# Normalised copy moved into the a norm, extra ones products, and a reordered start and routing in a two-layer decoder kernel

**Trace summary.** One profiled execution on the slowest core, in us unless ns is written; L12 is line 12 of the kernel. 1 busy time (PEld: TensorE's weight loads), 2 busy tenths in 40 slices (PEclk: granted clock), 3 DMA queues, 4 the chain that ended last, 5 costly groups with the idle time before them and its releaser, 6 DMA issues.

```text
span 1559.5 us, 20899 instructions
## 1 busy us (share of the span) xinstructions
PE 1511.3 (97%) x8023; PEld 1303.9 (84%) x8023; DVE 1250.4 (80%) x1316; ACT 936.8 (60%) x772; POOL 65.2 (4%) x81
## 2 busy tenths in 40 slices
PE   8999999999898899999999999999999999999997
PEld 7968999999796678888888888888888888887886
DVE  5976655544597699898989899888899888889885
ACT  5414433344351377777777777767777776776773
POOL 3402000000021000000000000000000000000000
PEclk9999999999999899999999999999999999999999
DMA  9616444454241479999979999989999998998980
GB/s 340 147 37 216 163 162 164 163 185 164 82 112 39 162 272 374 375 355 375 372 280 377 366 365 383 367 297 364 378 362 362 374 356 308 376 373 320 370 340 31
DMA packets 65319, 429.19 MB, mean 275 GB/s; under 512 B 9168, under 2 KB 13200, under 8 KB 13776
## 3 DMA queue, kind: packets, MB, share of 16 engines
q1 hardware_dynamic: 60320, 424.67, 73.1%
q0 software_dynamic: 1984, 2.10, 0.9%
q10 hardware_dynamic: 2928, 1.18, 0.3%
HBM read 425.55 MB, written 2.37 MB: 274 GB/s over the span
## 4 chain that ended last, share of the span: by engine, by line
issue 66%; PE 23%; DVE 9%; ACT 1%; POOL 1%; DMA 0%; ACTq 0%; DVEq 0%; POOLq 0%
PE bank L504 18%; PE bank L621 2%; DVE work L1387 2%; DVE w_lo L1172 2%; PE bank L485 1%; POOL rstd_tok L1776 1%; PE bank L477 1%; DVE work L1206 1%; ACT w_hi L950 0%; PE bank L494 0%; DVE h L1202 0%; DVE r L1282 0%; DVE r L1230 0%; PE bank L524 0%; DVE work L1290 0%
## 5 line engine op out<-in xcount | busy, mean ns | idle before, releaser
L1710 DVE TENSOR_TENSOR w_lo<-ring,w_hi 128x2048 fp32r<-128x2048 f32 x320 | 730.8, 2289 | 94.8 <-ACT w_hi L1108 94.1
L1108 ACT ACTIVATE w_hi<-ring 128x2048 fp32r<-128x2048 f32 x320 | 613.1, 1918 | 175.5 <-PE bank L791 175.4
L791 PE MATMUL bank<-w_hi,x_hi 128*128 128x512 f32 x896 | 355.1, 396 | 1.9 <-DVE w_lo L1710 1.6
L791 PE MATMUL bank<-w_hi,x_lo 128*128 128x512 f32 x896 | 349.4, 390 | 0.0
L791 PE MATMUL bank<-w_lo,x_hi 128*128 128x512 f32 x896 | 348.7, 389 | 0.0
L504 PE MATMUL bank<-x_hi,w_hi 128*128 128x290 f32 x688 | 207.5, 302 | 3.6 <-DVE x_lo L1183 3.6
L504 PE MATMUL bank<-x_lo,w_hi 128*128 128x290 f32 x688 | 205.5, 299 | 0.0
L504 PE MATMUL bank<-x_hi,w_lo 128*128 128x290 f32 x688 | 205.0, 298 | 0.0
L791 PEld LDWEIGHTS bank<-w_hi,x_hi 128*128 128x128 f32 x896 | 168.3, 188 | 37.8 <-issue 3.3
L791 PEld LDWEIGHTS bank<-w_hi,x_lo 128*128 128x128 f32 x896 | 168.2, 188 | 36.1
L791 PEld LDWEIGHTS bank<-w_lo,x_hi 128*128 128x128 f32 x896 | 168.4, 188 | 33.0
(11 more groups left out here) (248 smaller groups left out, 1852.7 us busy)
## 6 DMA issues: line engine op xcount, KB each, us to landing
ring<-in_w_e_gate SPq DMA_DIRECT2D x112, 1024.0 KB, 6.6
ring<-in_w_e_up SPq DMA_DIRECT2D x112, 1024.0 KB, 6.5
ring<-in_w_e_down SPq DMA_DIRECT2D x112, 1024.0 KB, 6.5
ring<-in_w_in SPq DMA_DIRECT2D x16, 1024.0 KB, 6.0
ring<-in_w_ff_gate SPq DMA_DIRECT2D x14, 1024.0 KB, 5.1
ring<-in_w_ff_up SPq DMA_DIRECT2D x14, 1024.0 KB, 5.0
ring<-in_w_ff_down SPq DMA_DIRECT2D x14, 1024.0 KB, 4.9
ring<-in_w_out SPq DMA_DIRECT2D x8, 1024.0 KB, 7.4
```

The costliest lines, as they stand in the source:

```text
L791: ins = mm(out, x, w[slot][:, columns], start=(first and n == 0), stop=(last and n == 2), skip_group_check=True)
L1108: A(w_hi[(CUT0 + p) % SPLIT][:, :], ring[(START + p) % SLOTS][:, :], ACT.Copy).then_inc(hi_done, 1)
L1710: V.tensor_tensor(w_lo[(CUT0 + p) % SPLIT][:, :], ring[(START + p) % SLOTS][:, :], w_hi[(CUT0 + p) % SPLIT][:, :].bitcast(F32), ALU.subtra ...
```

**Timings so far.**

| what | value |
|---|---|
| time, median of 3 runs | 1563.43 us (1562.70 to 1563.61) |
| the profiled execution | 1561.24 us, its span 1559.5 us |
| PE busy | 1511.3 us, 97% of the span |
| DVE busy | 1250.4 us, 80% |
| ACT busy | 936.8 us, 60% |
| mean granted TensorE clock | 0.992 |

**Reference program.**

```python
h = layer_norm(x)
for i in range(2):
    z = h @ w_in[i]                                   # 1024 -> 2048, four mixers
    y_a = silu(layer_norm(conv31(a_val * sigmoid(a_gate))))
    y_b = gelu(b_u) * (tril(w_s) @ layer_norm(gelu(b_v)) + b_s)
    y_c = c_b * conv3(c_c * c_x)
    y_d = (trailing_mean(d_in) - d_in) @ w_pool * scale
    h = layer_norm(ALPHA * h + concat(y_a, y_b, y_c, y_d) @ w_out[i])
    f = dense_swiglu(h) if i == 0 else top2_of_8_experts(h)
    h = layer_norm(ALPHA * h + f)
```

**Patch.**

- `finish` and `normalise`, which write the normalised `h` for `in` and `ffn0`, move from the early mixer to the a norm, with semaphores of their own; the sample products of layer 1 then lie in `h`.
- For the three deferred norms VectorE adds six of the eight blocks of squares to block 0 (`sum_squares`), and TensorE makes two ones products in place of eight. The cut that stood ahead of the variance now follows the root.
- At the start VectorE adds blocks 4 to 7 of the input, and the mean's ones products are five.
- The second chunk of the first projection goes by passes over all blocks (`z_first_chunk`), with the variance and the root between them; block 4 goes by passes too.
- `keep_warm` makes ones products into unused columns at eight places in the code, 79 in all.
- In a mixer, taps, scalings and cuts stand in a new order.
- At the routing the first selection is made after two of six low token parts.

The waits on `ln_xn` and `ln_out` use the new count `OUT_AT` everywhere.

```diff
@@ -205,9 +207,8 @@
         diag_s = sq_s.rearrange("p b t -> p (b t)")[:, 0:TT * P].rearrange("p (t n) -> p t n", t=TT)
 
         n_prod = DEC_BATCH * DEC_SEQ * TAPS_A
-        r_flat = r[:, :, :].rearrange("p k t -> p (k t)")
-        prod_s = [r_flat[:, b * n_prod:(b + 1) * n_prod].rearrange("p (s l t) -> p s l t", s=DEC_BATCH, l=DEC_SEQ)
-                  for b in range(MB)]
+        prod_s = [[v[:, :, :].rearrange("p k t -> p (k t)")[:, b * n_prod:(b + 1) * n_prod]
+                   .rearrange("p (s l t) -> p s l t", s=DEC_BATCH, l=DEC_SEQ) for b in range(MB)] for v in (r, h)]
 
         act_d = work[:, :].rearrange("p (f t) -> p f t", f=FB)
         gate_w, up_at = part(ybuf, 0, 2, TC)
...
@@ -462,6 +464,11 @@
         @block.tensor
         def _(pe):
             mm = nc.tensor.matmul
+
+            def keep_warm(b, n):
+
+                for _ in range(n):
+                    mm(bank[b][:, 384:512], ones[:, :], ones[:, :], start=True, stop=True)
 
             def ln_sums(name, x, sq, ready):
 
@@ -469,22 +476,37 @@
                 summed = name in SUMMED
                 if summed:
                     use = SUMMED.index(name)
+                    if name == "ffn0":
+                        pe.wait_ge(r_ready, KB + 1)
+                        keep_warm(6, 6)
                     pe.wait_ge(r_summed, (KB - 1) * (use + 1))
                     mm(bank[MEAN_BANK[name]][:, 0:TOKENS], ones[:, :], r_sums[use], start=True, stop=False)
                 left = D_ORDER[7] if name[:3] == "mix" else KB - 1
-                for b in [left] if summed else range(nb):
+                for b in [left] if summed else range(KB // 2) if name == "in" else range(nb):
                     ready(b)
                     last = mm(bank[MEAN_BANK[name]][:, 0:TOKENS], ones[:, :], x[:, b, :],
                               start=(b == 0 and not summed), stop=(b == nb - 1 or summed))
+                if name == "in":
+                    keep_warm(7, 8)
+                    pe.wait_ge(x_summed, KB // 2 - 1)
+                    last = mm(bank[MEAN_BANK[name]][:, 0:TOKENS], ones[:, :], sq[:, 0, :], start=False, stop=True)
                 last.then_inc(ln_mean, 1)
+                if name in ("in", "mix0", "ffn0"):
+                    keep_warm(4, 8)
                 yield
+                if name == "ffn1":
+                    keep_warm(1, 4)
                 if MEAN_BANK[name] == 7:
                     pe.wait_ge(ln_xc, LN_AT[name] + nb)
-                for b in range(nb):
+                if name in DEFERRED:
+                    pe.wait_ge(sq_summed, (KB - 2) * (DEFERRED.index(name) + 1))
+                for b in (0, KB - 1) if name in DEFERRED else range(nb):
                     pe.wait_ge(ln_sq, LN_AT[name] + b + 1)
                     last = mm(bank[7][:, 0:TOKENS], ones[:, :], sq[:, b, :], start=(b == 0), stop=(b == nb - 1))
                 last.then_inc(ln_var, 1)
                 yield
+                if name == "ffn1":
+                    keep_warm(1, 7)
 
                 pe.wait_ge(ln_rs, n + 1)
                 if name == "in":
...
@@ -504,40 +526,46 @@
                     ins = mm(out, w, x, start=(first and n == 0), stop=(last and n == 2), skip_group_check=True)
                 return ins
 
+            def z_first_chunk(c0, i, norm=None):
+
+                c = c0 + i
+                slot = cut_no(c) % SPLIT
+                w_slots = {"hi": w_hi[slot], "lo": w_lo[slot]}
+                x_parts = {"hi": x_hi, "lo": x_lo}
+                order = (("hi", "hi"), ("lo", "hi"), ("hi", "lo")) if i == 0 else (("hi", "hi"), ("hi", "lo"), ("lo", "hi"))
+                for turn, (w, x) in enumerate(order):
+                    if w == "lo":
+                        if norm is not None:
+                            next(norm)
+                        pe.wait_ge(lo_done, cut_no(c) + 1)
+                    elif turn == 0:
+                        pe.wait_ge(hi_done, cut_no(c) + 1)
+                    for k in range(KB):
+                        if i == 0 and turn == 0:
+                            pe.wait_ge(in_hi_done, in_cuts("in") + k + 1)
+                        if i == 0 and x == "lo":
+                            pe.wait_ge(in_lo_done, in_cuts("in") + k + 1)
+                        for n in range(FPC * i, FPC * (i + 1)):
+                            at = k * FPC * P + Z_BLOCKS[n] % FPC * P
+                            last = mm(bank[n][:, 0:TC], w_slots[w][:, at:at + P], x_parts[x][:, k, 0:TC],
+                                      start=(turn == 0 and k == 0), stop=(turn == 2 and k == KB - 1),
+                                      skip_group_check=True)
+                            if turn == 2 and k == KB - 1:
+                                last.then_inc(z_ready, 1)
+
             def z_first(layer, c0, norm):
 
                 if layer == 0:
-                    slot = cut_no(c0) % SPLIT
                     pe.wait_ge(bias_lo, 1)
-                    for turn, (w, x) in enumerate(((w_hi, x_hi), (w_lo, x_hi), (w_hi, x_lo))):
-                        if turn == 0:
-                            pe.wait_ge(hi_done, cut_no(c0) + 1)
-                        if turn == 1:
-                            pe.wait_ge(lo_done, cut_no(c0) + 1)
-                        for k in range(KB):
-                            if turn == 0:
-                                pe.wait_ge(in_hi_done, in_cuts("in") + k + 1)
-                            if turn == 2:
-                                pe.wait_ge(in_lo_done, in_cuts("in") + k + 1)
-                            for n in range(FPC):
-                                at = k * FPC * P + Z_BLOCKS[n] % FPC * P
-                                last = mm(bank[n][:, 0:TC], w[slot][:, at:at + P], x[:, k, 0:TC],
-                                          start=(turn == 0 and k == 0), stop=(turn == 2 and k == KB - 1),
-                                          skip_group_check=True)
-                                if turn == 2 and k == KB - 1:
-                                    last.then_inc(z_ready, 1)
+                    z_first_chunk(c0, 0)
+                    z_first_chunk(c0, 1, norm)
                     next(norm)
-                    z_block(layer, 2, c0)
-                    next(norm)
-                    z_block(layer, 3, c0)
                     return
                 n_first = 4
                 pe.wait_ge(lo_done, cut_no(c0) + n_first // FPC)
                 pe.wait_ge(bias_lo, DEFERRED.index("ffn0") + 1)
                 for k in range(KB):
-                    if k == 5:
-                        next(norm)
-                    if k == 7:
+                    if k == 6:
                         next(norm)
                     pe.wait_ge(in_lo_done, in_cuts("ffn0") + k + 1)
                     for n in range(n_first):
@@ -545,9 +573,20 @@
                                        x_hi[:, k, 0:TC], x_lo[:, k, 0:TC], k == 0, k == KB - 1)
                         if k == KB - 1:
                             last.then_inc(z_ready, 1)
+                next(norm)
 
             def z_block(layer, n, c0):
 
+                if layer == 0 and n == 4:
+                    c = c0 + n // FPC
+                    slot, at = cut_no(c) % SPLIT, Z_BLOCKS[n] % FPC * P
+                    for turn, (w, x) in enumerate(((w_hi, x_hi), (w_hi, x_lo), (w_lo, x_hi))):
+                        pe.wait_ge(lo_done if turn == 2 else hi_done, cut_no(c) + 1)
+                        for k in range(KB):
+                            last = mm(bank[n][:, 0:TC], w[slot][:, k * FPC * P + at:k * FPC * P + at + P], x[:, k, 0:TC],
+                                      start=(turn == 0 and k == 0), stop=(turn == 2 and k == KB - 1), skip_group_check=True)
+                    last.then_inc(z_ready, 1)
+                    return
                 if n % FPC == 0:
                     pe.wait_ge(lo_done, cut_no(c0 + n // FPC) + 1)
                 if n >= 6:
...
@@ -752,6 +791,7 @@
                 for k in range(4 * half, 4 * half + 4):
                     last = turn_tokens(2, k)
                 last.then_inc(h_turned, 1)
+            keep_warm(0, 12)
             pe.wait_ge(chosen_ready, 1)
             all_chosen = chosen.rearrange("p t e -> p (t e)")
             mm(bank[1][:, 0:24], before[:, :], all_chosen[:, 0:24], start=True, stop=False, skip_group_check=True)
@@ -762,12 +802,14 @@
                 last = mm(bank[0][:, 300:308], ones[:, :], chosen[:, s, :], start=(s == 0), stop=(s == TT - 1))
             last.then_inc(counts_ready, 1)
 
-            def gather_pair(p, q):
+            def gather_pair(p, q, first=False):
 
                 pe.wait_ge(sel_ready, p + 1)
                 for k in range(2 * q, 2 * q + 2):
                     for t in range(TT):
                         for rows in (h_tok_hi, h_tok_lo):
+                            if first and k % 4 == 0 and rows is h_tok_lo:
+                                pe.wait_ge(h_tok_lo_done, 6 if k else t + 2)
```

(149 more changed lines are left out.)

**Forecast.** TensorE was taken to bound the kernel as a whole, but not the parts touched: VectorE fills the mixers, TensorE waits at norms and routing. Terms of 7, 1.5, 5 and 3.5 us sum to 17: 1563.4 becomes 1546 us, range 1538 to 1555.

**Outcome.** The edit saved 0.92% of the run time.

| what | before | after |
|---|---|---|
| time, median of 4 runs each on one chip | 1563.52 us (1562.70 to 1565.11) | 1549.09 us (1548.75 to 1549.67) |
| ratio | | 0.9908, 95% interval 0.9896 to 0.9921 |
| the profiled execution | 1561.24 us, its span 1559.5 us | 1549.07 us, its span 1547.1 us |
| mean granted TensorE clock | 0.992 | 0.995 |

The kernel is faster by 14.4 us. The two spans that can be laid side by side differ by 12.4 us: the profiled execution of before was 2.3 us quicker than the median of its timed runs, so some 2 us of the gain lie outside the traces.

What follows compares the result with a forecast made beforehand.

Steps and rivals of the forecast that it cites:

- the largest term: The first mixer with its start: 7 us to be gained in all.
- two others: The norm before the dense part, net 1.5 us, and the norm before the second mixer with that mixer, net 5 us.
- the rival: The 79 ones products stand ahead of ready data, some 0.25 us each, cuts late: 1568 us; chance of slower 0.04.
- The first mixer with its start: Copy moves to the a norm, six of eight squares' products leave, second chunk runs beside the variance chain: 7 us.
- The norm before the dense part: 3.0 us of products leave, but the next chunk's low part waits behind the variance, 1.5 us: net 1.5 us.
- The norm before the second mixer and that mixer: Fuller clock worth about 2 us; products and copy 3.0 us each, half counted as VectorE's chain limits: net 5 us.
- The routing: Selection ahead of four of six low token parts, gather at fuller clock, partly held back by twelve ones products: 3.5 us.
- The experts: The stretch after the routing; the prediction's sum had no term for it.

**Why the time fell by 14 us, and where the prediction missed.**

**The main cause.** The three deferred layer norms (`in` at the input, `mix0` before the dense part, `ffn0` before the second mixer) were bound by TensorE, and the change took three of every four of their squares' products away from it: 16 passes in 4.04 us became 4 in 1.13. With those products put back alone the kernel took 1558.05 us, 9.0 us more than the changed kernel's 1549.09, and its span grew by 8.7 us, of the 12.4 us that the change had brought. Two more parts are needed beside it. With the ones products (products with a matrix of ones into unused columns, which keep TensorE busy) taken out alone the kernel took 1551.98 us (2.9 us more; the span of its profiled execution, the slowest of four, was 5.3 us longer), since TensorE then ran at clock 0.50 to 0.59 behind its waits at the start and at the norms. With the normalised copy put back among the taps (VectorE's steps of the convolution) it took 1555.44 us (6.4 us more; span 5.0 us longer), since VectorE has no free time there and has some in the a norm.

The three add up to 19.0 us of span (18.2 by the medians) and the change brought 12.4 (14.4), so they do not simply add, or the rest of it costs time. At two norms they plainly do not add. From the first residual to the kept root (the norm's scale, copied by VectorE) the norm before the dense part took 26.03 us before and 24.71 after, but 27.65 with the squares' products put back and 26.30 without the ones products. The norm before the second mixer took 27.85 and 23.76, and 26.60 and 27.39 in those two. Taken away one at a time the two parts are worth 4.5 and 6.5 us there, and the norms gained 1.3 and 4.1. At the first of these two norms neither brings anything without the other. VectorE's additions and a cut that now waits for the root work against them; these were not undone by themselves, so how much each costs stays open.

What else held the gain down: the clock lost behind the new wait for the last tap, 1.7 us in each mixer, as ones products in that wait showed (0.7 of it is a loss against the kernel before, which took 16.96 us from the last tap to the first residual at full clock); the order of ScalarE's first operations, some 0.7 us (as the first cut put ahead showed); and 1.3 us in the experts, which go with the clock behind one wait.

**The total: inside its range, in part by luck.** 1546 us was forecast, in a range of 1538 to 1555, with faster at 0.91; 1549.09 was measured. In the traces the largest term came 4.7 us short and two others brought 2.8 us more than forecast, and some 2 us of the measured gain lie in no trace. Of the rival, that the 79 ones products would stand in front of ready data and make it 1568 us, only a small part came: the 22 of the routing cost 0.9 us in the traces and 2.5 by the medians, those at the start and at the three deferred norms paid, and the 11 of the last norm changed nothing (1014.1 us from the first expert product to the end with and without them).

**The first mixer with its start, "7 us in all": this step failed.** It gave 2.3 us. The work that it took off was sized rightly (3.03 us of copy, 2.9 us of products), and two things that it had not counted ate it.

- *The start got no earlier.* The estimate had the second chunk of projection weights run beside the variance chain. But two of that chunk's three passes stand in TensorE's order ahead of the variance's products, which began at 25.03 us in place of 20.44. VectorE's additions of the squares, for which these products also wait, ended only at 24.60. ScalarE's first cut moved behind two scaled blocks and began at 11.55 in place of 9.08. A shorter root (0.85 us in place of 2.75) and the shorter products made up for most, and the root was copied at 30.08 us in place of 29.30; three other traces with the same start had it at 29.16 to 29.98.
- *The lead was lost again behind the b gate*, the step on VectorE, among the taps, that closes the b mixer, the second of four. The gate came 5.34 us earlier, but 2.4 us of that was work put off: 28 tap steps (11.17 us) follow it, where 22 (8.79 us) did. TensorE had finished all else and waited 4.1 us for the last tap, then was granted 0.67 of the clock. From the last tap to the first residual took 17.64 us, against 16.96 before. With ones products in that wait it took 15.95 us.

The forecast had looked at when the wait before the gate would end, and not at what the same engines would wait for next.

**The norm before the dense part, 1.5 us: 2.5.** The 3.0 us of products left the path nearly whole (2.9 us in the run that put them back). The ones products, in no term here, held the clock at this norm: with them taken out 1.6 us were lost. If the two add, 4.5 us stand on one side and 2.5 came, so 2.0 us and not 1.5 worked against them; whether that is the low part waiting behind the variance, as forecast, no run shows. Of the 2.5 us, 1.3 came at the norm and 1.2 in the dense part behind it.

**The norm before the second mixer and that mixer, 5 us: 6.8.** Right in mechanism, each part too small. The ones products gave 3.6 us at the norm and not 2, because without them the low clock held for longer than the 5 us put down: 0.63, 0.50 and 0.59 in three stretches of 4 us, which makes some 10 us at the lower level. The squares gave 2.8 and the copy 3.9 (0.9 of it by a longer low clock behind the last tap), where 1.5 each had been put down because VectorE's own chain would limit; it did not. These are 10.3 us where 6.8 came: at the norm the first two do not add, as said above, and in the mixer stood again the wait for the last tap with its low clock (0.62), which was in no term.

**The routing, 3.5 us: 2.2.** The selection did come ahead of the low token parts and its wait of 3.88 us is gone, and the gather ran at full clock. The ones products ahead of the positions were named as a brake but given no size: positions for which the choice had been made at about 521.2 us waited for them to 523.08. Without the routing's ones products the stretch was 0.9 us shorter (and the kernel 2.5 us faster by the medians).

**The experts, 0: they took back 1.3 us.** In both traces TensorE waits once for 2.4 us for the low part of an expert's output, late in the experts. In the 60 us around that place the granted clock was 0.97 after and 1.00 before. All eight traces of before, after and the experiments have this wait: the six with 0.97 took 1014.1 us from the first expert product to the end, the two with 1.00 took 1012.7 and 1012.9. The change does not touch this, and it is left open why the same wait costs the clock in some traces and not in others.

**What to carry to other kernels.**

Find the engine that bounds each norm or hand-over before moving work: the squares' products were worth their full 2.9 us wherever TensorE held the chain, and the copy was worth 2 to 4 us only where VectorE was full. A wait that is moved earlier is not gone: follow the same engines to their next wait, and ask what clock TensorE will have behind it. Filling products belong where TensorE would stand idle in any case (16 of them in a wait of 4.1 us gave 1.7 us), and not in front of products whose data comes first (22 of them cost 0.9 us in the traces). Two parts that serve one chain have to be undone together as well as singly: where the products left TensorE without the ones products, the norm before the dense part was no shorter than before (26.30 us against 26.03).

**What the runs showed of the hardware.**

*The clock behind a wait.* After about 4.1 us without work TensorE was granted 0.67 and 0.62 of its clock over the next 4 us, a mean of its two levels, 1.2 and 2.4 GHz; with the wait filled by ones products it was granted 1.00 in both places. The Trainium skill, page "TensorE: Matmul & The Clock Gate", section "HAM oscillation — how this bites in real kernels", says that a wait for data between two groups of products, when it is long enough, throttles the engine again, so that the next group starts cold; the two waits of 4.1 us agree. The shorter wait of 2.4 us in the experts was followed by a lower clock in six of the eight traces (0.97 over 60 us) and by none in two (1.00).

*GpSimd's root beside VectorE.* The same operation on 128x3 numbers took 2.75 and 2.86 us where VectorE was making a cut, 1.77 us beside the normalised copy, 1.06 us beside taps, and 0.85 to 0.88 us where VectorE stood waiting: at `mix0` in both traces, at `in` and `ffn0` only after the change, and in the a norm of the kernel with the copy put back among the taps. At `in` the wait that the change puts in front of VectorE's cut makes the root 1.9 us shorter (2.75 - 0.85). The Trainium skill, page "SBUF — State Buffer", section "Who interferes with whom", says that a VectorE instruction with two inputs in SBUF contends with a GpSimd instruction that reads SBUF, for a shared pair of ports under an exclusive lock. The durations agree in that the root is longer beside such instructions; that the engine was blocked and not merely slowed is not visible in them.

*Taps beside GpSimd.* The taps may be held up in turn. In the trace of after four taps took 2.73 us from 41.48 us on, while GpSimd made its triangular selections (39.27 to 44.06 us), and 1.66 us from 44.50 us on. The kernel before has 3.10 us from 40.99 us on, beside the same selections, and 1.66 at 53.16. The order of GpSimd's work against the taps was not varied, so that it is the cause is not shown, and what this costs in the end stays open.
